# The convolution of the first chunk behind the last attention head: a copy out of PSUM, and a new first PSUM bank for the gates

### What is the reference?

```python
cb, cc, cx = three projections of h          # (S, 1024) each
u = causal_short_conv(cc * cx, conv_w[l])    # 3 taps, depthwise
y_conv = (cb * u) @ w_branch_conv[l]
merged = jax.nn.sigmoid(g_a + ba) * y_attn + jax.nn.sigmoid(g_b + bb) * y_conv
x = x + gate1 * (merged @ w_out[l])
```

### Which lines change?

ScalarE copies cb of chunk 0 from its bank to `tm[s]`, an SBUF buffer of 128x512 float32 that the gates use later, and the product in `taps` reads it there. For the other chunks it still reads the bank. The count of banks is set to 0 ahead of the first gate.

```diff
@@ conv_units, taps
-            B.tt('dve', self.yT[:, c, :], B.psf(b), u, ALU.mult)
+            B.tt('dve', self.yT[:, c, :], B.psf(b) if t else self.tm[s], u, ALU.mult)
@@ conv_units, third
                 b = bank()
                 for k in range(8):
                     B.mm(B.psf(b), w[:, k, 0, :], self.hc[t % 2][:, k, :], k == 0, k == 7)
+                if t == 0:
+                    B.act(self.tm[s], B.psf(b), AF.Copy)
                 if t or c == 7:
                     taps(c, s, b)
                 else:
@@ run
         B, io = self.B, self.io
+        B.bank = 0
         B.dma('sp', self.g1b, io['gbd'][0], rk=[('gbd', 0, 0), ('gbd', 0, 1)])
```

### Where does the old version spend its time?

The page is one execution under the profiler, slowest core; times in us unless marked ns, Lnnn a source line. Parts: engine busy times, 40 slices in busy tenths (PEclk is TensorE's granted clock), DMA queues, the critical chain, the costliest instruction groups (busy, mean ns, idle before and its releaser), DMA issues.

```text
span 2442.7 us, 37622 instructions; the slowest of 8 cores (2430.3 to 2442.7 us)
## 1 busy us (share of the span) xinstructions
PE 2388.4 (98%) x12212; PEld 1169.1 (48%) x12212; DVE 1082.5 (44%) x1570; ACT 808.2 (33%) x1381; POOL 301.0 (12%) x506
## 2 busy tenths in 40 slices
PE   6899999999999999999999999999999999999998
PEld 5445555555544444444444444444444444444444
DVE  3233377667573535344363544434343333333333
ACT  2455446565643133131322313413131212212131
POOL 0000123232243121211112111000000000000000
PEclk9999999999999999999999999999999999999999
DMA  8776554454435565665655566941101020101101
GB/s 251 203 254 237 167 121 103 109 104 99 124 124 165 189 209 192 209 201 199 195 203 182 201 197 186 230 160 52 52 35 63 24 87 18 70 35 52 44 27 52
DMA packets 76029, 331.29 MB, mean 136 GB/s; under 512 B 8640, under 2 KB 22080, under 8 KB 65600
## 3 DMA queue, kind: packets, MB, share of 16 engines
q1 hardware_dynamic: 70800, 286.94, 34.4%
q0 software_dynamic: 5040, 41.95, 9.9%
HBM read 308.93 MB, written 83.89 MB: 161 GB/s over the span
## 4 chain that ended last, share of the span: by engine, by line
PE 94%; DVE 2%; DMA 1%; issue 1%; ACT 1%; SPq 0%; DVEq 0%; POOL 0%; ACTq 0%; POOLq 0%
PE ps L243 93%; ACT big L264 1%; PE ps L247 1%; DMA vd<-big 1%; DVE big L272 1%; DVE big L267 1%; DMA big<-x 0%; DMA big<-wa 0%; DVE big L277 0%; DVE big L281 0%; SPq L287 0%; DVEq L174 0%; ACT L264 0%; POOL big L267 0%; DVE big L361 0%
## 5 line engine op out<-in xcount | busy, mean ns | idle before, releaser
L243 PE MATMUL ps<-big 128*128 128x512 bf16 (+3 forms) x11700 | 2359.8, 364 | 24.8 <-DVE big L267 13.8
L243 PEld LDWEIGHTS ps<-big 128*128 128x128 bf16 (+1 forms) x11700 | 1136.0, 102 | 1234.3 <-issue 46.8
L267 DVE TENSOR_TENSOR big<-ps,big 128x512 f32<-128x512 f32 (+3 forms) x971 | 688.8, 725 | 994.2 <-PE ps L243 592.1
L264 ACT ACTIVATE big<-ps 128x512 f32<-128x512 f32 (+2 forms) x604 | 354.7, 597 | 659.3 <-PE ps L243 495.9
L264 ACT ACTIVATE big<-big 128x512 bf16<-128x512 f32 (+6 forms) x412 | 268.6, 657 | 730.3 <-DVE big L267 623.6
L267 POOL TENSOR_TENSOR big<-big 128x256 bf16<-128x256 bf16 (+2 forms) x273 | 215.9, 792 | 1751.9 <-ACT big L264 1247.6
L264 ACT ACTIVATE big<-ps,big 128x512 f32<-128x512 f32 (+1 forms) x248 | 170.0, 738 | 233.9 <-PE ps L243 200.2
L277 DVE SCALAR_TENSOR_TENSOR big<-big 128x512 f32<-128x512 f32 (+4 forms) x192 | 180.0, 943 | 72.8 <-POOL big L272 49.2
L267 DVE TENSOR_TENSOR big<-big 128x512 f32<-128x512 f32 (+3 forms) x155 | 107.1, 691 | 22.0 <-DVE big L267 6.8
L281 DVE CAST big<-ps 128x512 bf16<-128x512 f32 x76 | 51.9, 689 | 124.7 <-PE ps L243 116.0
L272 DVE TENSOR_SCALAR big<-big 128x1024 bf16<-128x1024 f32 (+5 forms) x125 | 58.4, 505 | 107.7 <-ACT big L264 88.7
(11 more groups left out here) (12 smaller groups left out, 13.3 us busy)
## 6 DMA issues: line engine op xcount, KB each, us to landing
big<-wgb SPq DMA_DIRECT2D x64, 896.0 KB, 6.0
big<-wcb SPq DMA_DIRECT2D x64, 768.0 KB, 4.4
big<-x SPq DMA_DIRECT2D x64, 512.0 KB, 6.0
big<-wa SPq DMA_DIRECT2D x16, 1024.0 KB, 6.7
x1s<-big SPq DMA_DIRECT2D x32, 512.0 KB, 2.9
big<-x1s SPq DMA_DIRECT2D x32, 512.0 KB, 3.2
out<-big SPq DMA_DIRECT2D x31, 512.0 KB, 2.6
big<-vd SPq DMA_DIRECT2D x11, 1024.0 KB, 12.3
```

The source lines that it names most:

```text
L243: return self.P.add('pe', lambda E: E.matmul(out, lhsT=lhsT, rhs=rhs, start=start, stop=stop), reads=[lhsT, rhs], writes=[out])
L264: return self.P.add('act', lambda E: E.activation(out=out, in_=in_, func=func, **kw), reads=rd, writes=wr)
L267: return self.P.add(eng, lambda E: E.tensor_tensor(out=out, in0=a, in1=b, op=op), reads=[a, b], writes=[out])
```

### How long did it take before?

| | us |
|---|---|
| time, median of 3 runs (2442.56 to 2909.19) | 2444.38 |
| the profiled execution, its time | 2444.35 |
| its span, slowest core (others from 2430.3) | 2442.7 |
| TensorE matmuls busy | 2388.4 (98%) |
| VectorE busy | 1082.5 (44%) |
| ScalarE busy | 808.2 (33%) |
| GpSimd busy | 301.0 (12%) |

### Faster or slower?

New time over old: 0.9932, so faster.

The changed kernel takes 2428.74 us (median of all its 7 executions; lowest 2425.60) against 2443.56 us for the kernel before in the same comparison. The ratio is 0.9932, 95% interval 0.9921 to 0.9944; applied to 2443.56 us it gives 2426.9 us. So the change gains 0.68%, 16.6 us (by the interval 13.7 to 19.3), where the forecast had 11.3 us, taken from 2444.38 us.

A forecast was written before the change was run, and what follows sets the result against it. The prediction took the kernel as bound by TensorE, busy for 98% of the span. Its terms 5.5 + 4.3 + 3 = 12.8 us, less 1.5 us, gave a gain of 11.3 us, to 2433 us, range 2427 to 2441.

The forecast's parts named there:

- its discounts: Amounts held back behind the last attention head: 5.5 of 7.0 us and 3 of 5.0 us counted, 1.5 us taken off.
- The six short waits: TensorE behind the last attention head, held for the third product's bank: 5.5 of 7.0 us counted as gained.
- The eight copies: ScalarE, busy for 29 of 66 us behind the last head: eight copies of about 0.6 us stay off the path.
- The forecast's way to a slower kernel: Copies delay the last head's second products, gates meet loading weights: about 2452 us; slower by over 2% has chance 0.01.
- The wait ahead of the first gate: Longest wait, 4.5 us, ends with VectorE's last attention addition; with bank 0 the gate starts at about 742, 4.3 us gained.
- The clock: TensorE at 0.83, 0.50 and 0.92 of full speed from 720 us on: 5.0 us lost, 3 counted as gained.
- The scatter: Clock varying elsewhere in the kernel: 1.5 us taken off the summed gain of 12.8 us.

### Why was the prediction right about the mechanism and short on the size?

The measured outcome: the changed kernel takes 0.9932 of the time before (interval 0.9921 to 0.9944), about 16.6 us less. The forecast was a gain of 11.3 us, to 2433 us; it had the mechanism, and the step that failed is its discounts: 1.7 us taken off the waits, 2 us off the clock and 1.5 us for scatter, none of which the runs show. The main cause, shown: TensorE stood idle seven times for PSUM banks that VectorE freed late, 11.5 us in all, and ran part of the work around these waits at the low clock. The change takes away all seven. Between two common points of its timeline TensorE went from 916.3 to 900.1 us: 11.2 us of this are waits, about 4.2 us the clock (before the change it was at 0.83, 0.50 and 0.92 in three windows around the waits, after it at 1.00), and about 0.8 us neither.

**The six short waits: right cause, too little counted.** The forecast said that the third product of a group of channels (cb) kept its bank until VectorE's product had read it (it says since the chunk before; in the code it is since the group before), and that the copy would win 5.5 of 7.0 us, because ScalarE frees the bank about a microsecond after the matmuls. With the copy alone all six waits were gone on every core. With the copies made but the product still reading the bank, they were back, 8.0 us. The 1.5 us that the forecast held back are not there: after the change no short wait is left.

**The eight copies cost nothing.** The forecast kept ScalarE off the path; its copies took about 0.6 us each, and no wait of TensorE in the changed stretch is on ScalarE. The forecast's way to a slower kernel was that the copies hold up the exponentials and that the gates run into weights that still load, with eight waits of 1 us and two of 6 us. Of this there is one wait for a gate's weights, 0.3 us on the slowest core and none to 0.8 us on the others.

**The wait ahead of the first gate: right.** The forecast counted 4.3 of its 4.5 us as gained, because the gate's first three groups of matmuls take that long and hide the last tap; measured are 4.5. With the start bank alone the wait was gone, and no wait for the last product of the convolution (yT) took its place. The wait was a matter of order on VectorE. The last addition of attention, which frees bank 4, stands behind the last tap, and that tap waits for ScalarE and GpSimd. The banks that the first gate takes from 0 on do not hang on it: no wait is left there.

**The clock: the term that was mis-sized.** The forecast read 5.0 us of low clock off the windows and counted 3 of them, because short waits remain. Both numbers are off. Its 5.0 us took the five microseconds from 745 to 750 us at half clock as 2.5 us lost, though TensorE worked in only 3.5 of them and waited in the rest; read so, the clock cost 1.7 us from 720 to 730, 1.75 us from 745 to 750 and 0.8 us from 750 to 760 us, about 4.2 us together. And no short waits remain, so all of it came back: from 640 to 770 us every core shows full clock after the change. The part counted as 3 is thus about 4.2 us, and about 0.8 us more came from something that the forecast did not name, by estimate the stops themselves, each of which costs a little more than the wait that is listed. That the two together make its 5.0 us is luck.

**The scatter: a term without a row behind it.** The forecast took 1.5 us off for scatter of the clock elsewhere. Between the two slowest cores everything outside the stretch differs by 16.8 - 16.2 = 0.6 us, in favour of the change. One pair of executions can't show that there is never scatter; it shows that here it cost nothing.

Put together, the forecast's 5.5 + 4.3 + 3 - 1.5 = 11.3 us should have been 11.2 + 4.2 + 0.8 = 16.2 us: 1.4 us more for the waits, 1.2 us for the clock, 0.8 us for the stops, and 1.5 us that were not to be taken off. The rows of the kernel before had the waits and the clock in full; the discounts were the error.

**The parts do not simply add.** With the copy alone the ratio was 0.9970, with the start bank alone 0.9977, together 0.9932. Within the intervals that is nearly a sum (0.30% + 0.23% against 0.68%). Between the common points the parts won 7.9 and 7.2 us on the cores shown, 15.1 us together, and the whole 16.2. The traces show where the difference lies. The copy alone brings TensorE earlier to the wait for bank 4, which grows from 4.5 to 6.0 us, and the clock falls to 0.58 behind it; only with the other start bank are these 1.4 us won too. The bank alone leaves the six waits and a stretch at 0.83.

A note on the clock fits here. The Trainium skill, "TensorE: Matmul & The Clock Gate", section "A second HAM failure mode: psum-queue depth-cycling", says that short idles of TensorE between groups of matmuls that cycle through PSUM banks make its clock swing between half and full rate, and that this costs throughput. This case's traces agree in kind: before the change the clock was 0.83, 0.50 and 0.92 in windows around the waits of 2.0 and 4.5 us, after it 1.00. They also show that not every such series costs clock: before the change the wait of 2.0 us was followed by low clock on core 7 (45 matmuls in 8.67 us) and not on core 0 (6.99 us), and with the start bank alone core 7, with five waits of 5.7 us on VectorE from 690 to 770 us, had 1.00 over that stretch. The Trainium skill, "Perfetto Trace Analysis", section "Matmuls", wants independent groups rotated through banks so that emptying one overlaps the next. Here the rotation was there, and still stopped when one bank of three was kept for a late reader; the six waits of 7.0 us show it.

### What carries over to other kernels?

When TensorE waits for a bank, look at who reads it last and what stands ahead of that reader in its engine's program order: the reader itself may have been ready long before. A copy out of PSUM by an idle engine pays if its only use is to end that wait early, even though the product behind it gets slower (692 to 874 ns here). Count each wait that goes at full length, add the low clock around it, for the time only in which the engine worked, and take something off only for a wait that the rows show will come in its place.

### What had not been expected

- The clock's share differs between cores. The stretch lost 5.0 us besides its waits on core 7, about 4.2 us of it to the clock. On the cores at 913.7 us, with the same 11.5 us of waits, it was 913.7 - 899.6 - 11.5 = 2.6 us, about 1.7 us of it the clock: there it did not fall at the wait of 2.0 us, and the 536 matmuls behind the longest wait took 117.53 instead of 118.40 us. Why the cores differ was not tried.
- The product from SBUF was slower than the one from PSUM, 874 against 692 ns, with GpSimd busy for 43.7 of the 66 us around it, and for 36.1 of them before the change. Whether GpSimd is the reason was not tried.
